# Slabs in parts, four x1 buffers, split tables, and block 1's x ahead of slab 2 in a two-layer decoder trunk

### What is the reference?

```python
# layer 0: retention, 4 heads, dk 256, dv 512, chunks of 128; layer 1: gated MLP with a spatial mix
def _retention_block(q, k, v, s0, lg):
    scores = jnp.einsum('bihd,bjhd->bhij', q, k) * decay[None]
    o = jnp.einsum('bhij,bjhe->bihe', scores, v)
    o = o + jnp.einsum('bihd,bhde->bihe', q, s0) * cross[None, :, :, None]
    s1 = jnp.exp(L * lg)[None, :, None, None] * s0 + jnp.einsum('bjhd,bjhe->bhde', k_dec, v)
    return o, s1
def _retention_mixer(x, s0, pos, w_in, gn_gain, w_out):
    q, k, v, g = jnp.split(x @ w_in, [1024, 2048, 4096], axis=-1)    # q, k get the rotary turn
    s1, o = lax.scan(step, s0, (to_chunks(q), to_chunks(k), to_chunks(v)))
    o = group_norm(o) * gn_gain
    return (jax.nn.silu(g) * o) @ w_out, s1
def _chunk_mlp_mixer(x, w_in, ln_g, ln_b, w_s, b_s, w_out):
    u, v, g = jnp.split(x @ w_in, 3, axis=-1)                        # 2048 each
    v = _layer_norm(gelu(v), ln_g, ln_b)
    mixed = jnp.einsum('gij,bcjgd->bcigd', tril(w_s), v) + b_s       # in chunks of 128
    return (gelu(u) * mixed * silu(g)) @ w_out, v
# each layer: x <- LayerNorm(ALPHA * x + mixer(x)); prompt and sample tokens, states are outputs too
```

### Which lines change?

- GpSimd queues block 1's x ahead of the identity and slab 2; slabs 3 to 5 are no longer queued at the start, but in units 2 and 3.
- Tiles 0 and 1 of unit 1 are made (and their rope done) ahead of the first scores; unit 1's other six tiles are spread over its chunks 0 to 2, none in chunk 3.
- The mask and cross tables lie together for each head; head 0's part is loaded at the start, the rest with cols in unit 2.
- The rope table of unit n+1 is loaded in chunk 0 of unit n, not in chunk 2.
- x1 has four bf16 buffers (two of them where the gated tiles gt lie), with four semaphores.
- Slabs 16 and 17 are loaded in four parts each, one for each tc from 5 to 12 (before: whole, at tc 9 and 12).
- The second ones-matmul moves from tc 11 to 13; spread and bias of cbT from tc 12, 13 (13, 14) to 14, 15 (15, and behind the loop).
- VectorE scales two rows of w_out at a time, in the chunks with v tiles.

```diff
@@ tables, buffers @@
+    tabs = np.stack([mask, crossb.reshape(128, H, 128)], 2)
-        xb = [at(f"xb{i}", p0 + 24576 + 2048 * i, [128, D], BF16) for i in range(2)]
+        xb = [at(f"xb{i}", (p0 + 24576, p0 + 26624, a0 + 31232, a0 + 33280)[i], [128, D], BF16) for i in range(4)]
@@ shared @@
+        def tiles(n, c):
+            if n == 1:
+                return order(1)[2 * c + 2:2 * c + 4]
+            return order(min(n, NU - 1))[2 * c:2 * c + 2]
...
+            if i in (16, 17):
+                return part_ld[i - 16], 64
+        x_slot = [0, 1, 0, 1, 0, 1, 0, 1, 2, 3, 0, 1, 2, 3, 0, 1]
@@ tensor @@
+                    if g == 0:
+                        proj(1, 0, {})
+                        proj(1, 1, {})
...
-                if tc in (8, 11):
-                    i = tc // 10
+                if tc in (8, 13):
+                    i = tc // 13
@@ scalar, x1_bf16 @@
-                if k >= 2:
-                    act.wait_ge(x1T_ld[k % 2], 16 * (k // 2))
+                if x_use[k] > 0:
+                    act.wait_ge(x1T_ld[x_slot[k]], 16 * x_use[k])
+                elif k == 8:
+                    for i in range(3):
+                        act.wait_ge(gst[i], 16 * (22 if i == 0 else 21))
...
-                if tc in (9, 10, 12, 13):
+                if tc in (9, 10, 14, 15):
@@ gpsimd @@
+            def load_part(i, t):
+                if t == 0:
+                    s, n = slab_free(i - 6)
+                    pool.wait_ge(s, n)
+                cs = slice(t * 1024, (t + 1) * 1024)
+                pool.dma_start(out=slab[i % 6][:, cs], in_=di['w2'][i - 16][:, cs]).then_inc(part_ld[i - 16], 16)
...
             load_slab(1)
+            pool.dma_start(out=XT[:, 1, :, :], in_=di['xT'][1]).then_inc(xT_ld[1], 16)
             pool.dma_start(out=identb[:], in_=di['ident']).then_inc(id_ld, 16)
             load_slab(2)
-            pool.dma_start(out=XT[:, 1, :, :], in_=di['xT'][1]).then_inc(xT_ld[1], 16)
...
-            for i in range(3, 6):
-                load_slab(i)
...
+                    if n == 2 and c % 2 == 0:
+                        load_slab(3 + c // 2)
+                    if n == 3 and c == 0:
+                        load_slab(5)
...
-                if tc in (9, 12):
-                    load_slab(13 + tc // 3)
-                if tc in (10, 11, 13, 14):
+                if 5 <= tc < 13:
+                    load_part(16 + (tc - 5) // 4, (tc - 5) % 4)
+                if tc in (10, 11, 15):
@@ sync @@
-            sp.dma_start(out=tabs[:], in_=di['tabs']).then_inc(cst_ld, 16)
+            sp.dma_start(out=tabs[:, 0:260], in_=di['tabs'][:, 0:260]).then_inc(cst_ld, 16)
...
+                    if c == 0 and n + 1 < NU:
+                        load_cs(n + 1)
...
-                    if c == 2 and n + 1 < NU:
-                        load_cs(n + 1)
```

More of the change, by code:

```diff
@@ L42, in _consts @@
     crossb = np.broadcast_to(cross.reshape(1, H * 128), (128, H * 128))
-    c['tabs'] = np.ascontiguousarray(np.concatenate([kdec16, mask.reshape(128, H * 128), crossb], 1))
+    tabs = np.stack([mask, crossb.reshape(128, H, 128)], 2)
+    c['tabs'] = np.ascontiguousarray(np.concatenate([kdec16, tabs.reshape(128, H * 256)], 1))
     half = 128
@@ L107, in build_program @@
         kdec = tabs[:, 0:4]
-        mask = v3(tabs[:, 4:516], 4)
-        cross = v3(tabs[:, 516:1028], 4)
+        mask = [tabs[:, 4 + 256 * h:132 + 256 * h] for h in range(H)]
+        cross = [tabs[:, 132 + 256 * h:260 + 256 * h] for h in range(H)]
         cols = at("cols", c0 + 4384, [128, 48], F32)
@@ L202, in build_program @@
         slab_ld = [sem(f"slab_ld{i}") for i in range(8)]
+        part_ld = [sem(f"part_ld{i}") for i in range(2)]
         cs_ld = [sem(f"cs_ld{i}") for i in range(2)]
@@ L208, in build_program @@
         r_st = [sem(f"r_st{i}") for i in range(6)]
-        x1T_ld = [sem(f"x1T_ld{i}") for i in range(2)]
+        x1T_ld = [sem(f"x1T_ld{i}") for i in range(4)]
         lnb_ld = sem("lnb_ld")
@@ L340, in slab_need @@
                 return slab_ld[slab_home(i)], 16
-            return slab_ld[i % 6], 16 * (i // 6 + (0 if i % 6 < 2 else 1))
+            if i in (16, 17):
+                return part_ld[i - 16], 64
+            return slab_ld[i % 6], 16 * (i // 6 + (0 if i % 6 < 2 or i > 17 and i % 6 > 3 else 1))
         r_slot = [2, 3, 0, 1, 2, 3, 4, 5, 0, 1, 2, 3, 4, 5, 0, 1] + [k % 4 for k in range(16)]
         r_use = [r_slot[:k].count(r_slot[k]) for k in range(32)]
+        x_slot = [0, 1, 0, 1, 0, 1, 0, 1, 2, 3, 0, 1, 2, 3, 0, 1]
+        x_use = [x_slot[:k].count(x_slot[k]) for k in range(16)]
         def r_before(k):
@@ L647, in tensor_program @@
                             first_values()
-                    elif n < NU:
+                    elif n < NU and tiles(n, c):
                         then = {}
@@ L653, in tensor_program @@
                             then[6] = (qs_pool, n_qs(g))
-                        proj(n, order(n)[2 * c], then)
+                        proj(n, tiles(n, c)[0], then)
+                    elif n < NU:
+                        pass
                     elif c == 0:
@@ L677, in tensor_program @@
                         continue
-                    if n < NU:
-                        proj(n, order(n)[2 * c + 1], {})
-                    else:
+                    if n < NU and tiles(n, c):
+                        proj(n, tiles(n, c)[1], {})
+                    elif n == NU:
                         out_proj(c, 1, RING, 0, 12 if c == 0 else 16)
@@ L714, in tensor_program @@
                         if s == 0:
-                            need((x1T_ld[tc % 2], 16 * (tc // 2 + 1)))
+                            need((x1T_ld[x_slot[tc]], 16 * (x_use[tc] + 1)))
                         for k in range(8):
@@ L856, in x1_bf16 @@
             def x1_bf16(k):
-                if k >= 2:
-                    act.wait_ge(x1T_ld[k % 2], 16 * (k // 2))
+                if x_use[k] > 0:
[3 more added lines that the diff above has]
+                        act.wait_ge(gst[i], 16 * (22 if i == 0 else 21))
                 r = R[r_slot[k]]
-                act.activation(xb[k % 2][:], r[:], AF.Copy)._wait_ge(ln_dve, k + 1).then_inc(xb_act, 1)
+                act.activation(xb[x_slot[k]][:], r[:], AF.Copy)._wait_ge(ln_dve, k + 1).then_inc(xb_act, 1)
                 act.dma_start(out=x1scr[k], in_=r[:]).then_inc(r_st[r_slot[k]], 16)
@@ L875, in scalar_program @@
                     w = unit(g)
-                    ia, ib = order(min(n, NU - 1))[2 * c:2 * c + 2]
+                    ia, ib = tiles(n, c) or (None, None)
                     if g >= 0:
@@ L882, in scalar_program @@
                         state(g)
-                    if n < NU and ia >= 4:
+                    if n < NU and ia is not None and ia >= 4:
                         values(n, ia)
@@ L888, in scalar_program @@
                         sample_in(n // 4)
-                    if n < NU and ib >= 4:
+                    if n < NU and ib is not None and ib >= 4:
                         values(n, ib)
@@ L900, in scalar_program @@
                 x1_bf16(tc - 1)
-                if tc in (9, 10, 12, 13):
+                if tc in (9, 10, 14, 15):
                     for ft in range(4):
-                        spread((0, 4, 8, 12)[(9, 10, 12, 13).index(tc)] + ft)
+                        spread((0, 4, 8, 12)[(9, 10, 14, 15).index(tc)] + ft)
             for hf in range(2):
@@ L965, in masked @@
                     dve.wait_ge(po_full, g - 1)
-                dve.tensor_tensor(scb[g % 2][:], bank[Z][:, 0:128], mask[:, g // 16, :], ALU.mult)._wait_ge(sc_full, g + 1).then_inc(sc_dve, 1)
+                dve.tensor_tensor(scb[g % 2][:], bank[Z][:, 0:128], mask[g // 16], ALU.mult)._wait_ge(sc_full, g + 1).then_inc(sc_dve, 1)
             def state(g):
@@ L1006, in scaled_rows @@
             def scaled_rows(t):
-                if t == 0:
-                    dve.wait_ge(col_ld, 16)
                 w = row4[(12 + t // 4) % 6][:, t % 4, :]
@@ L1122, in vector_program @@
                     w = unit(g)
-                    ia, ib = order(min(n, NU - 1))[2 * c:2 * c + 2]
+                    ia, ib = tiles(n, c) or (None, None)
+                    if g == 0:
+                        rope(1, 0)
+                        rope(1, 1)
                     if g >= 0:
@@ L1126, in vector_program @@
                             dve.wait_ge(cst_ld, 16)
+                        if g == 16:
+                            dve.wait_ge(col_ld, 32)
                         masked(g)
@@ L1147, in vector_program @@
                         sample_gated(n // 4 - 1)
-                    if n < NU and ia < 4:
+                    if n < NU and ia is not None and ia < 4:
                         rope(n, ia)
@@ L1153, in vector_program @@
                         centred(c)
-                    if 13 <= n < NU:
-                        scaled_rows(4 * (n - 13) + c)
+                    if 13 <= n < NU and ia is not None and ia >= 4:
```

(29 more changed lines are left out.)

### What does the profiler show before the change?

One profiled execution on the slowest core, in us unless ns is written; L12 is line 12 of the kernel. 1 busy time (PEld: TensorE's weight loads), 2 busy tenths in 40 slices (PEclk: granted clock), 3 DMA queues, 4 the chain that ended last, 5 costly groups with the idle time before them and its releaser, 6 DMA issues.

```text
span 1129.9 us, 16463 instructions; the slowest of 8 cores (1119.4 to 1129.9 us)
## 1 busy us (share of the span) xinstructions
PE 1054.1 (93%) x5375; PEld 480.5 (43%) x5482; DVE 752.2 (67%) x1140; ACT 428.9 (38%) x643; POOL 539.7 (48%) x714
## 2 busy tenths in 40 slices
PE   5799999999999999999794999999999999999996
PEld 1244444444444444444341444444444444444442
DVE  1256666766776677858681878655567768656687
ACT  0256555565656555543112333333300233433200
POOL 6256666676667665746231522433332217543422
PEclk9899999999999999999896999999999999999998
DMA  9999999789997998899999989544445646836132
GB/s 162 179 200 237 221 258 228 209 214 262 237 225 193 259 230 213 217 220 276 291 233 261 253 161 166 129 76 75 75 93 169 120 72 98 163 59 102 38 147 80
DMA packets 121254, 200.57 MB, mean 178 GB/s; under 512 B 58064, under 2 KB 66528, under 8 KB 114880
## 3 DMA queue, kind: packets, MB, share of 16 engines
q1 hardware_dynamic: 92528, 102.90, 37.1%
q0 software_dynamic: 8928, 54.66, 29.6%
q10 hardware_dynamic: 19712, 41.95, 11.7%
HBM read 180.53 MB, written 61.01 MB: 214 GB/s over the span
## 4 chain that ended last, share of the span: by engine, by line
PE 70%; DMA 13%; DVE 7%; issue 4%; POOL 2%; SPq 2%; ACT 1%; DVEq 0%; ACTq 0%; POOLq 0%
PE ps L765 17%; PE ps L611 12%; PE ps L717 9%; PE ps L478 8%; PE ps L480 7%; PE ps L502 7%; DMA sb_XT<-xT 3%; DMA sb_csb<-cs 2%; DMA sb_XT<-sb_xb 2%; DMA sb_R<-x 2%; PE ps L542 2%; PE ps L574 1%; PE ps L746 1%; PE ps L575 1%; DVE sb_ropet L991 1%
## 5 line engine op out<-in xcount | busy, mean ns | idle before, releaser
L765 PE MATMUL ps<-sb_XT,sb_slab 128*128 128x512 bf16 x997 | 228.3, 379 | 1.8 <-issue 0.3
L1450 POOL TENSOR_TENSOR sb_YT<-sb_gelu,sb_mixt 128x512 bf16<-128x512 f32 x64 | 82.0, 1281 | 129.0 <-DVE sb_mixt L1237 120.5
L765 PEld LDWEIGHTS ps<-sb_XT,sb_slab 128*128 128x128 bf16 x1024 | 97.4, 98 | 107.8 <-issue 0.9
L478 PE MATMUL ps<-sb_XT,sb_slab 128*128 128x512 bf16 x498 | 125.4, 394 | 16.9 <-DMA sb_slab<-w 12.2
L611 PE MATMUL ps<-sb_slab,sb_gTi 128*128 128x512 bf16 x500 | 117.9, 391 | 8.1 <-DMA sb_gTi<-gscr 7.0
L502 PE MATMUL ps<-sb_slab,sb_XT 128*128 128x512 bf16 x497 | 120.0, 381 | 3.8 <-DMA sb_slab<-w 3.0
L480 PE MATMUL ps<-sb_slab,sb_XT 128*128 128x512 bf16 x468 | 112.5, 379 | 3.1 <-DVE sb_ropet L991 2.3
L1004 DVE SCALAR_TENSOR_TENSOR sb_stu<-sb_stu,ps 128x1024 f32<-128x1024 f32 x64 | 78.0, 1219 | 52.0 <-PE ps L575 52.0
L717 PE MATMUL ps<-sb_slab,sb_XT 128*128 128x512 bf16 x501 | 110.6, 379 | 0.7 <-issue 0.2
L1339 POOL TENSOR_TENSOR sb_gt<-sb_on,sb_sg 128x512 bf16<-128x512 f32 x64 | 81.4, 1273 | 61.2 <-ACT sb_on L832 54.6
L827 ACT ACTIVATE sb_s1b<-sb_stu 128x1024 bf16<-128x1024 f32 x64 | 67.7, 1057 | 112.5 <-DVE sb_stu L1004 112.2
(11 more groups left out here) (154 smaller groups left out, 1698.9 us busy)
## 6 DMA issues: line engine op xcount, KB each, us to landing
sb_slab<-w POOLq DMA_DIRECT2D x44, 1024.0 KB, 15.2
sb_stu<-st SPq DMA_DIRECT2D x64, 512.0 KB, 5.7
ss<-sb_stu ACTq DMA_DIRECT2D x64, 512.0 KB, 6.3
sb_csb<-cs SPq DMA_DIRECT2D x16, 512.0 KB, 6.3
gscr<-sb_gT SPq DMA_DIRECT2D x64, 128.0 KB, 6.0
sb_gTi<-gscr SPq DMA_DIRECT2D x16, 512.0 KB, 7.9
sb_R<-x SPq DMA_DIRECT2D x16, 512.0 KB, 9.2
x1scr<-sb_R ACTq DMA_DIRECT2D x16, 512.0 KB, 8.8
```

Source lines behind the costliest of these rows:

```text
L478: ins = pe.matmul(pt, col[s % 6][:, i, k, :], XT[:, b, k, :], start=(k == 0), stop=(k == 7))
L765: ins = pe.matmul(pt, col[sl % 6][:, t, k, :], XT[:, 2 * hf + bl, k, :], start=(k == 0), stop=(k == 7))
L1450: pool.tensor_tensor(YT[:, 4 * u[1] + u[2], 512 * u[3]:512 * u[3] + 512], gelu[q % 3][:], mixt[q % 2][:], ALU.mult).then_inc(yt_pool, 1)
```

### How long did it take before?

| what | value |
|---|---|
| time, median of 3 (lowest, highest) | 1152.13 us (1142.5, 1330.38) |
| profiled execution: its time / span of the slowest core | 1131.42 us / 1129.9 us |
| spans of the 8 cores | 1119.4 to 1129.9 us |
| PE busy | 1054.1 us (93%) |
| DVE, POOL, ACT busy | 67%, 48%, 38% |

### Faster or slower?

The kernel now needs 2.1% more time.

The new kernel takes 1170.96 us (median of 4 runs, 1161.46 to 1172.83) against 1147.32 us before (median of 4); the ratio is 1.0212, 95% interval 1.0112 to 1.0313, so it is slower clear of the noise, by 1 to 3%. Ratios leave out executions in which a whole die lags or that end over 1.5% above the fastest of the same kernel (here the one of 1330.38 us before), and since single cores fall behind in some executions of either kernel, means and medians over all cores are given beside them. In the profiled execution two of the eight cores end far behind the rest: 1170.3 and 1166.7 us, the other six 1131.3 to 1145.1 us.

What follows compares the result with a forecast made beforehand. The prediction took TensorE, busy 93% of the span, as the bound, with time to win only in its waits and lower clock. Opening 5 us plus projection 13 us made 18 us, from 1152 to 1134 us, range 1112 to 1153.

Steps and rivals of the forecast that it cites:

- The opening gains 5 us: Start of the kernel: one of two TensorE waits (about 2.5 us) and the 2.3 us rope wait go; 5 us with clock.
- The bias-table wait of 10 to 18 us goes: First output projection: four x1 buffers and chunk 13 should remove the matmul's wait, 18.3 us slowest core, 10.0 us core 0.
- Part of it comes back as waits for gated tiles, net gain 13 us: First output projection: gated-tile waits, 7.0 us before, grow as data share the same queues; net gain 13 us, clock included.
- After the stretch DMA has room: Behind the first output projection: the x1 transposes may slip there; no size of its own given.
- The named way to a slower kernel: Projection: slab parts and freer transposes delay gated tiles, 3 us per chunk, lower clock, 1180 us; slower by over 2%: 0.06.

### Why was the prediction wrong?

The prediction was 1134 us, from 1112 to 1153 us, a gain of 18 us; measured were 1170.96 us, 2.1% slower than before (ratio 1.0212, interval 1.0112 to 1.0313), and slower by over 2% had been given a chance of 0.06.

**The main cause** of the slower time is that DMA transfers which the change moved or delayed by a little met others in the same engines. On the slowest cores it is one meeting at the start of the v stage (the MLP's first matmuls, behind the output projection). GpSimd adds the last two biases of the table (2.4 us) ahead of issuing slabs 18 to 20, so that slabs 21 and 22 follow 19.7 us later and not 22.0 us, and on these cores the queue of the slabs does not run dry. The last x1 transposes, and behind them 64 KB of sample rows, then get one packet of 0.28 KB for each slab packet of 7.6 KB (216 against 217 packets in 10 us). On core 0 the sample rows took 31.7 us from issue to use, and VectorE stood for 22.9 us; the v stage took 82.3 and 86.4 us on cores 0 and 3 instead of 58 us, 24 us of the 40 us between the two profiled executions (1170.3 against 1129.9 us). With the two additions alone put behind the slabs the kernel took 1150.41 us (ratio 1.0132, interval 1.0065 to 1.0199) and the mean core 1137 us instead of 1145 us, with no v stage above 67.4 us. Counted over the profiled executions: with the two additions ahead of the slabs and the transposes ahead of the sample rows (the new kernel and three variants), 8 of 32 cores had a v stage above 75 us; with the 22.0 us between the issues (the kernel before and two variants), none of 24.

That this meeting holds the v stage is shown; that the time would come back without it is not. With the sample rows issued ahead of the last two transposes every v stage took 58 us and the kernel still 1164.49 us, because the slabs behind them took up to 50.2 us to land and other cores fell behind; and the ratio with the additions put back, 1.0132, has an interval that overlaps with the new kernel's.

**The rest**, 15 us of the 22 us that the mean core lost in the profiled executions, is spread: 8.0 us in the first output projection from chunk 4 on, 4.9 us in chunks 12 to 60, 1.5 us up to chunk 12. (Over all executions the mean core lost 16 to 18 us, so the 22 us are on the high side.) Loading slabs 16 and 17 whole, two x1 buffers, slabs 3 to 5 at the start and the old bias order together brought the mean core from 1145 us to 1130 us, against 1127 us before, so that these four carry most of the loss of the mean core. The metric is the slowest core, and there single cores still fell behind in six of 11 runs: the median of all 11 is 1159.56 us against 1137.75 us. In the profiled one it was the projection (139.4 us on one core, median 113.7 us), and which of the kept parts makes that likelier was not tried. How the loss in the projection divides between slab parts and buffers is not settled: its median was 119.5 us, 113.5 us with whole slabs, 116.7 us with two buffers, 113.7 us with all four undone, and 113.0 us before.

**Step by step.**

- *The opening gains 5 us.* It gained nothing: chunk 8's scores start at 103.8 us (median) where they started at 103.0 us. TensorE's wait for slab 2 fell from 1.7 to 3.6 us to between nothing and 2.6 us, and the wait behind the rope (2.3 us on the slowest core) went, as foreseen. But the wait for block 1's x, 2.2 to 4.1 us before, is 4.9 to 5.9 us now, since less work is left in front of it, and the mask of chunk 2 came 3.4 us late on every core, because the tiles moved between chunks met VectorE's work on the sample rows. The sum counted TensorE's waits and not what VectorE does in each chunk.
- *The bias-table wait of 10 to 18 us goes* (TensorE waits there for the bank that ScalarE copies to the table cbT). It did, on all cores.
- *Part of it comes back as waits for gated tiles, net gain 13 us.* All of it came back, and more: these waits grew from a mean of 7.2 us a core to 24.2 us, against a bias-table wait of 11.7 us on the mean core. Even with the four parts undone the two together were 17.8 us (median) where they had been 18.5 us. The row that told it was at hand: the DMA engines at a share of 1.08 in this stretch. Here a wait of TensorE that was taken away showed the next one. This was the step that failed; the prediction had the mechanism and priced it far too low. The engines also moved less: over the 95 us from 545 us on a mean of 254 GB/s a core, 277 GB/s before, at about the same share. Core 0, before and in the new kernel (busy of PE, PEld, DVE, ACT, POOL; clock, DMA share, GB/s):

```profile
545.00:640.00 95.00, 80.04 (x362) 34.34 (x370) 62.36 (x79) 22.10 (x33) 31.79 (x34) 0.91 1.08 281
```

```profile
545.00:640.00 95.00, 68.27 (x271) 27.45 (x269) 51.99 (x67) 14.41 (x20) 29.93 (x32) 0.86 1.09 234
```

- *After the stretch DMA has room.* It did not where it mattered: in the v stage slabs 18 to 22 filled it, and the delayed bias additions, which the main cause starts from, were listed in the change and put at nothing. The trace of the kernel before had it, at a DMA share of 0.95 over the v stage of its slowest core, but TensorE was busy there for 56.25 of 57.8 us and nothing showed as a wait:

```profile
650.60:708.40 57.80, 56.25 (x271) 25.23 (x276) 46.98 (x92) 21.08 (x34) 16.91 (x27) 1.00 0.95 163
```

- *Putting off slabs 3 to 5* had no term at all. Chunks 12 to 60 took a median of 362.9 us, 355.8 us before, and 353.8 us with these slabs at the start again, which cost 3.5 us up to chunk 12.

The named way to a slower kernel, slab parts and transposes ahead of the gated tiles at 3 us a chunk and 1180 us, was real in its first half: the waits for gated tiles sum to 19.4 to 32.0 us a core, on core 0 five of 2.4 to 6.8 us.

### What carries over to other kernels?

In a stretch where the DMA engines are full, a wait of TensorE that is removed can move to the next transfer, as all of it did here; price such a change at nothing unless it also takes transfers away. A stage without waits has no room either when its DMA share is near 1 (0.95 in the v stage before). Ask of every transfer that is moved, put off or split which small load stands behind it and which in-order engine waits for that load; a small load that VectorE needs should not queue behind many small packets while large ones fill the other queue. On eight cores the time is that of the unluckiest: an event of 25 us on one core in four (8 of 32 here) sets it nearly always.

### What was not expected of the hardware?

- Two queues shared the engines by packets and not by bytes: 217 packets with 1.65 MB against 216 with 0.06 MB in 10 us.
- A transpose packet of 0.25 KB took 0.03 us of an engine on that core and 0.64 us, over 12 us, on one where the sample rows went ahead of the last transposes.
- A shift of 2.3 us in the issue of three slabs changed one core's time by 25 us or not at all.
- While TensorE stood in the v stage its granted clock fell; windows of 10 us of core 0 (busy of PE, PEld, DVE, ACT, POOL; clock, DMA share, GB/s):

```profile
695.00:705.00 10.00, 7.76 (x36) 3.32 (x34) 0.00 (x0) 0.60 (x1) 0.20 (x1) 1.00 1.02 177
705.00:715.00 10.00, 0.00 (x0) 0.00 (x0) 0.00 (x0) 0.00 (x0) 0.00 (x0) 0.51 0.84 149
715.00:725.00 10.00, 7.38 (x24) 2.83 (x24) 9.43 (x19) 2.99 (x5) 0.40 (x2) 0.63 0.02 2
725.00:735.00 10.00, 4.57 (x20) 1.77 (x19) 6.50 (x11) 2.49 (x4) 1.02 (x2) 0.71 0.81 153
```

It is 0.51, near the lower of its two levels (1.2 of 2.4 GHz), in the idle window, and still 0.63 and 0.71 in the two after it, so the wait costs more than its own length: 24 matmuls take 7.38 us in the window behind it, where 36 had taken 7.76 us.
